# The first gate moved from the attention output into the columns of w_out, on GpSimd

## The edit

The gate row `gmix[0]` is no longer multiplied into each output tile by VectorE. GpSimd multiplies it into the eight row blocks of `w_out` (128x1024 each), two blocks in unit 2, two in unit 3, four in unit 4, each after that unit's division. The first transfer of `w_out` gets its own semaphore, TensorE waits for all eight scaled blocks, and VectorE adds the PSUM tile to `h` in one instruction.

```diff
-        mixt = xu[:, 2 * D:4 * D].rearrange("p (b d) -> p b d", b=2)
...
-        wout_in = sem("wout_in")
+        wout_in = [sem(f"wout_in{i}") for i in range(2)]
+        wo_scaled = sem("wo_scaled")
...
+        WO_SCALE = {2: (0, 1), 3: (2, 3), 4: (4, 5, 6, 7)}
...
@@ block.gpsimd, in each attention unit u
                 pool.tensor_tensor(part, part, sm[:, u % 2, 4, :].unsqueeze(2).broadcast_to([P, GH, 256 - lo]),
                                    ALU.mult).then_inc(prob_ready, 1)
+                for q in WO_SCALE.get(u, ()):
+                    if q == 0:
+                        pool.wait_ge(gbc_in, 16)
+                        pool.wait_ge(wout_in[0], 16)
+                    if q == WO_EARLY:
+                        pool.wait_ge(wout_in[1], 16)
+                    pool.tensor_tensor(wo[:, q, :], wo[:, q, :], gmix[0], ALU.mult).then_inc(wo_scaled, 1)
...
@@ block.vector
             def mix_in(t):
 
                 dve.wait_ge(mix_banked, t + 1)
-                link(dve.tensor_tensor(mixt[:, t % 2, :], mix_ps[t][:, :], gmix[0], ALU.mult))
-                dve.tensor_tensor(h[:, t, :], h[:, t, :], mixt[:, t % 2, :], ALU.add
-                                  ).then_inc(h_ready, 1)
+                dve.tensor_tensor(h[:, t, :], h[:, t, :], mix_ps[t][:, :], ALU.add).then_inc(h_ready, 1)
...
                 if u == ATT_U - 1:
-                    dve.wait_ge(gbc_in, 16)
                     mix_in(0)
...
@@ block.tensor
                 if t == 0 and a == 0:
-                    pe.wait_ge(wout_in, 32)
+                    pe.wait_ge(wo_scaled, KD)
```

More of the change, by code:

```diff
@@ L425, in _ @@
                     sp.wait_ge(proj_ready, 6)
-                    sp.dma_start(wo[:, 0:WO_EARLY], wo_src[:, 0:WO_EARLY]).then_inc(wout_in, 16)
+                    sp.dma_start(wo[:, 0:WO_EARLY], wo_src[:, 0:WO_EARLY]).then_inc(wout_in[0], 16)
                 if n == WO_AT[1]:
                     sp.wait_ge(proj_ready, 16)
-                    sp.dma_start(wo[:, WO_EARLY:], wo_src[:, WO_EARLY:]).then_inc(wout_in, 16)
+                    sp.dma_start(wo[:, WO_EARLY:], wo_src[:, WO_EARLY:]).then_inc(wout_in[1], 16)
                 load_ada(n)
```

## The computation

```python
mod = cond @ w_ada[layer] + b_ada[layer]
sh1, sc1, g1, sh2, sc2, g2 = [m[:, None, :] for m in jnp.split(mod, N_MOD, axis=-1)]
u = rms_norm(h, norm_mix[layer]) * (1 + sc1) + sh1
...
    attn = sliding_window_attention(q, k, v, sinks[j])
    conv = short_conv_mixer(bg, cg, xv, conv_w[j])
    mix = jnp.concatenate([attn, conv], axis=-1) @ w_out[j]
...
h = h + g1 * mix
u = rms_norm(h, norm_ffn[layer]) * (1 + sc2) + sh2
h = h + g2 * grouped_moe(u, w_router, b_router, w_gate[layer], w_up[layer], w_down[layer])
```

## Where the time went without the edit

| | |
|---|---|
| median of 3 runs | 782.37 us (781.77 to 783.32) |
| the profiled execution | 781.47 us, span 779.6 us |
| PE busy | 677.0 us (87%) |
| DVE busy | 346.9 us (44%) |
| ACT busy | 167.8 us (22%) |
| POOL busy | 112.9 us (14%) |
| mean granted TensorE clock | 0.928 |

### Profiler output for the unedited kernel

How to read it: one execution, slowest core, us unless ns; L and a number is a source line. 1 busy time by engine, 2 the same in 40 slices (tenths; PEclk the granted TensorE clock), 3 DMA queues, 4 the chain that set the end, 5 groups by cost and what they waited for, 6 DMA issues and landing times. The chain is left out here.

```text
span 779.6 us, 7210 instructions
## 1 busy us (share of the span) xinstructions
PE 677.0 (87%) x2441; PEld 355.9 (46%) x2441; DVE 346.9 (44%) x623; ACT 167.8 (22%) x422; POOL 112.9 (14%) x87
## 2 busy tenths in 40 slices
PE   4899989999899955999999999179299999999960
PEld 2455434444444453455455454069255544554520
DVE  2226698999952356222232231336643223222312
ACT  4101121322212322121122121046022211211212
POOL 0000001001210032012212220100201222122020
PEclk8899999999999965999999999779589999999995
DMA  8999989978870376488888988525606889898326
GB/s 267 314 387 373 360 292 325 340 243 300 273 267 22 141 276 249 176 314 335 310 314 337 333 301 314 190 109 173 270 27 224 333 319 322 312 347 313 113 35 231
DMA packets 59930, 204.27 MB, mean 262 GB/s; under 512 B 13510, under 2 KB 22878, under 8 KB 47612
## 3 DMA queue, kind: packets, MB, share of 16 engines
q1 hardware_dynamic: 45012, 183.62, 62.1%
q0 software_dynamic: 10096, 19.45, 10.2%
q10 hardware_dynamic: 4792, 0.82, 0.6%
HBM read 193.06 MB, written 27.30 MB: 283 GB/s over the span
## 5 line engine op out<-in xcount | busy, mean ns | idle before, releaser
L1541 PE MATMUL ps<-ring,work 128*128 128x512 f32 x384 | 170.1, 596 | 0.0
L1541 PEld LDWEIGHTS ps<-ring,work 128*128 128x128 f32 x384 | 73.3, 192 | 90.7 <-issue 90.5
L844 DVE SCALAR_TENSOR_TENSOR acc<-adaw,cond,acc 128x1024 f32<-128x1024 f32 x70 | 97.4, 1391 | 10.1 <-DMA adaw<-in_w_ada_dram 8.2
L531 POOL DMA_INDIRECT h_dram<-work x32 | 50.6, 1581 | 309.0 <-DVE work L1159 285.3
L1140 DVE TENSOR_TENSOR work<-work,ps 128x256 f32<-128x256 f32 x32 | 13.5, 421 | 177.9 <-ACT work L753 177.8
L1564 PE MATMUL psY<-ring,work 128*128 128x512 f32 x192 | 86.6, 594 | 1.2 <-ACT work L763 1.2
L1396 PE MATMUL psY<-xu,ring 128*128 128x512 f32 x192 | 86.0, 601 | 0.0
L1159 DVE SCALAR_TENSOR_TENSOR work<-psY,work,gbc 128x512 f32<-128x512 f32 x64 | 45.1, 746 | 74.4 <-PE psY L1564 74.4
L753 ACT ACTIVATE work<-ps 128x256 f32<-128x256 f32 x32 | 12.3, 384 | 271.6 <-PE ps L1541 271.6
L1396 PEld LDWEIGHTS psY<-xu,ring 128*128 128x128 f32 x192 | 35.9, 192 | 45.4 <-issue 45.3
L747 ACT ACTIVATE work<-psA,modc,scl 128x128 f32<-128x128 f32 x120 | 45.2, 457 | 51.7 <-PE psA L1531 51.7
(11 more groups left out here) (183 smaller groups left out, 641.0 us busy)
## 6 DMA issues: line engine op xcount, KB each, us to landing
adaw<-in_w_ada_dram SPq DMA_DIRECT2D x84, 512.0 KB, 5.3
ring<-in_w_gate_dram SPq DMA_DIRECT2D x24, 1024.0 KB, 4.8
ring<-in_w_up_dram SPq DMA_DIRECT2D x24, 1024.0 KB, 7.0
ring<-in_w_down_dram SPq DMA_DIRECT2D x24, 1024.0 KB, 11.4
xu<-in_w_gate_dram SPq DMA_DIRECT2D x8, 1024.0 KB, 4.9
xu<-in_w_up_dram SPq DMA_DIRECT2D x8, 1024.0 KB, 7.0
xu<-in_w_down_dram SPq DMA_DIRECT2D x8, 1024.0 KB, 11.0
work<-in_w_ada_dram SPq DMA_DIRECT2D x12, 512.0 KB, 10.4
```

The source lines that it names most:

```text
L531: pool.indirect_dma_start(out=h_dram[l], out_offset=bass.IndirectOffsetOnAxis(tok_i[:, e:e + 1], 0), in_=yrow[:, e % 2, :], in_offset=None ...
L844: dve.scalar_tensor_tensor(total, adaw[:, n % ABUF, :], cond[:, k:k + 1], total if k else brow[:, :], ALU.mult, ALU.add).then_inc(mac_step, 1)
L1541: ins = pe.matmul(gu_ps[j % 2][:, :].rearrange("p (a f) -> p a f", a=2), xgT[:, j % 2, k, :], w_gu(j % 4)[:, :, k, :], start=(k == 0), sto ...
```

## On the chip

The edit cost 1.4% of the run time.

| | before | after |
|---|---|---|
| median | 782.85 us | 794.61 us |
| ratio, 95% interval | | 1.0144 (1.0101 to 1.0188) |
| the profiled execution | 781.47 us, span 779.6 us | 793.77 us, span 792.0 us |
| DVE busy | 346.9 us | 357.1 us |
| POOL busy | 112.9 us | 136.7 us |

What follows compares the result with a forecast made beforehand. It took the attention units as bound first by TensorE and from about unit 5 by VectorE; 11 us lost to GpSimd products less 2.5 us gained made 8.5 us slower, 791 us, range 785.5 to 796 us.

Steps and rivals of the forecast that it cites:

- VectorE is the bound from about unit 5 of the eight attention units, and what it loses reaches the end: Attention units: VectorE has hardly a gap from 127 to 215 us; its losses before TensorE's 4.28 us wait reach the end.
- The two engines hinder each other: Units 2 to 4: GpSimd products and VectorE's modulation sums reading SBUF slow each other; six sums took 9.17 us, not 7.84.
- 1.3 to 1.5 us per product, 11 us in all: Units 2 to 4: each of eight GpSimd products costs VectorE 1.3 to 1.5 us, about 11 us before unit 5's division.
- Two waits of TensorE shorter by 1.2 us each, 2.5 us in all: Before tiles 1 and 3, dropping VectorE's gate multiplies gives back 1.2 us each, 2.5 us in all; other tiles give nothing.
- The sum: Whole kernel: 11 us lost and 2.5 us gained make it 8.5 us slower, 791 us.
- The strongest way to the other side: All eight products fit beside VectorE's PSUM reads and small operations, costing under 1 us: 780.5 us; chance of over 0.2% faster 0.10.
- Longer waits may lower TensorE's granted clock a little: TensorE behind the longer waits: its granted clock may fall a little; no size given, the present turn already slow at 1.61 us.

## Afterwards

### Why the prediction was right, but for one size

The main cause of the outcome, a loss of 11.8 us: eight 128x1024 products on GpSimd, each reading two SBUF operands, stopped VectorE for 1.9 us each, 15.2 us in all, in a stretch where VectorE sets the pace. With the products added alone to the kernel before (written to a scratch tile) it took 799.27 us for 783.19 us; with fills of the same scratch tile, which read nothing, in the products' places, 785.57 us.

- **VectorE is the bound from about unit 5 of the eight attention units, and what it loses reaches the end: right, and it is so earlier.** The argument was VectorE's timeline almost without gaps and TensorE's single wait of 4.28 us. From unit to unit the whole loss stayed: VectorE's softening of the scores in unit 5 started 14.4 us later, that of unit 6 as well, and the span grew by 12.4 us after the gains. TensorE's slack was used up at the end of unit 3, where a first wait of 4.8 us appeared, for a modulation sum and not for GpSimd's division of the probabilities.
- **The two engines hinder each other: right.** The sums that GpSimd's division had already stretched before were stretched more: six from 9.17 us to 13.11 us beside two products. With fills in the same place they stayed at 9.16 us, so it is not GpSimd's being busy or its writing; its reading of SBUF is what is left, though a fill also computes nothing.
- **1.3 to 1.5 us per product, 11 us in all: too small; it was 1.9 us and 15.2 us.** This is the term that was mis-sized. The price was read from GpSimd's division beside modulation sums, three of which took 5.42 us for 3.92 us. But the division takes 1.89 us undisturbed, a gate product 2.32 us (four took 9.27 us where VectorE stood idle); its second operand is a full row and not a few broadcast columns. Both cost VectorE their own undisturbed length less about 0.4 to 0.6 us. That the operand's form makes the difference in length was not tried.
- **Two waits of TensorE shorter by 1.2 us each, 2.5 us in all: right in the traces.** They are the waits before the output products of tiles 1 and 3, for an addition that had become one pass. The waits of 1.41 and 1.85 us became none and 0.6 us. With the one-pass addition alone, and no gate at all, the trace showed 2.2 us gained between unit 5 and the product of tile 3, and a span of 777.3 us for 779.6 us; the medians, 781.92 us for 783.19 us, have an interval that includes zero.
- **The sum.** -2.5 us and +11 us made 8.5 us and 791 us. With the measured price it is 15.2 - 2.5 = 12.7 us; the times gave 11.8 us and the spans 12.4 us. The units show what stands between 12.7 and the spans' 12.4 us: a start that was 1.4 us earlier, 0.6 us more waiting for a transfer, and some 0.5 us of slower TensorE.
- **The strongest way to the other side, products that fit beside VectorE's PSUM reads and small operations:** it happened only in small part. In unit 4 an addition of VectorE from PSUM ran beside a gate product in its undisturbed 0.68 us, and the loss per gate product was 1.82 us rather than 1.97 us.
- **Longer waits may lower TensorE's granted clock a little: right, and small.** The granted clock was 0.63 between 196.7 and 212.2 us, where TensorE mostly waited (0.89 before), and the output product behind the wait took 8.55 us for 8.25 us. VectorE set the end of that stretch, but behind it TensorE was 0.66 us slower than before, and some 0.4 us of this delayed tile 1's output product, for which it no longer had to wait for VectorE. The forecast's sum had no term for it.

### What to carry to other kernels

Before work is moved from VectorE to an idle GpSimd, ask what it reads and what VectorE reads beside it: here 4.9 us of VectorE's passes, half of them off the path, were paid with 15.2 us of stops. Work that GpSimd did while VectorE waited was free (four products in an 11 us wait cost nothing that could be measured), and so were fills beside instructions with two SBUF operands. Take the price from an instruction of the same shape and operands; a neighbour with a broadcast operand was 0.4 us shorter, and that was multiplied by eight.

### What the runs showed of the hardware that was not expected

- Beside back-to-back gate products both engines slowed: two multiply-adds of 128x511 took 5.49 us where they take 1.54 us, 1.97 us more for each, while the products stretched to 2.65 to 3.31 us each (means by unit) from 2.32 us. The first of these multiply-adds ran from 163.31 to 166.04 us and the product beside it from 162.95 to 165.49 us: it ended 0.55 us behind the product's end, where alone it takes 0.77 us.
- Fills that read nothing left multiply-adds with two SBUF operands alone, but held a `tensor_scalar` with one as well: 3.41 us beside the division and fills, 1.63 us beside the division alone, 0.48 us undisturbed.
- The full loss of 1.9 us is less than a product's 2.32 us: VectorE is not held for the whole of GpSimd's time. The gate products' recorded times beside it, 23.8 us for eight, lie further still above the 15.2 us lost.
